# Tables, x blocks and reloads issued in another order, and the head output ahead of the outer products, in a two-layer retention and gated-MLP step

### What does this kernel compute?

```python
def _retention_block(q, k, v, s0, lg):          # q, k after rotary (cos and sin)
    scores = einsum('bihd,bjhd->bhij', q, k) * decay
    o = einsum('bhij,bjhe->bihe', scores, v)
    o = o + einsum('bihd,bhde->bihe', q, s0) * cross
    k_dec = k * exp((L - 1 - idx) * lg)
    s1 = exp(L * lg) * s0 + einsum('bjhd,bjhe->bhde', k_dec, v)
    return o, s1
# y = (silu(g) * normalize(o) * gn_gain) @ w_out
```

### What does the change do?

Five things are put in another order; nothing is added or taken away.

- In each chunk TensorE's head output (`ret_out`, into PO) comes before the sample's outer product (`outer`, into X and Y).
- SyncE issues the tables of unit `n + 1` in chunk 0 of unit `n`, ahead of that chunk's state load, and not in chunk 2 behind it.
- GpSimd issues x of block 3 at chunk 0 of unit 2 (`g = 4`), and not at chunk 2 of unit 1; slabs 3, 4 and 5 go out at `g` = 6, 7, 8 and not 4, 5, 6.
- The reload of a gated chunk is issued ahead of the store of x1, and the loads that set up layer 2 (`wsT`, `bsp`, `causal`) one or two passes of the loop later.
- The sample's bf16 copy on ScalarE goes ahead of that of chunk 12 of x1, and its transposes on TensorE, and their copy on VectorE, one pass later.

```diff
 # TensorE
                     if g >= 0:
+                        ret_out(g)
                         outer(g)
-                        ret_out(g)
...
-                if tc == 14:
+                if tc == 15:
                     take(('strn', 'x', 0), Z)
                     pe.wait_ge(sxb_act, 1)
                     transposes(Z, xsb, 8, NS, strn_full)
 # ScalarE
+                if tc == 13:
+                    act.wait_ge(sln_dve, 1)
+                    act.activation(xsb[:], Rs[:], AF.Copy).then_inc(sxb_act, 1)
                 x1_bf16(tc - 1)
...
-                if tc == 13:
-                    act.wait_ge(sln_dve, 1)
-                    act.activation(xsb[:], Rs[:], AF.Copy).then_inc(sxb_act, 1)
                 x1_T(tc - 2)
 # VectorE
-                if tc == 14:
+                if tc == 15:
                     dve.wait_ge(strn_full, strn_no[('x', 0)] + 1)
                     dve.tensor_copy(XTs[:], v3(bankb[Z][:, 0:8 * NS], 8)).then_inc(strn_dve, 1)
 # GpSimd
-                    if n == 1 and c in (0, 2):
-                        load_x(2 + c // 2)
-                    if n == 2 and c < 3:
-                        load_slab(3 + c)
+                    if n in (1, 2) and c == 0:
+                        load_x(n + 1)
+                    if g in (6, 7, 8):
+                        load_slab(g - 3)
 # SyncE
+                    if c == 0 and n + 1 < NU:
+                        load_cs(n + 1)
                     load_state(g + 3)
...
-                    if c == 2 and n + 1 < NU:
-                        load_cs(n + 1)
...
                     if n == NU and c > 0:
+                        load_gated(c + 2)
                         store_R(c - 1)
-                        load_gated(c + 2)
...
+                load_gated(tc + 2)
                 store_R(tc - 1)
-                load_gated(tc + 2)
-                if tc == 4:
+                if tc == 5:
                     store_gated(NG - 2)
                     store_gated(NG - 1)
+                if tc == 6:
                     sp.wait_ge(po_full, NG)
                     sp.dma_start(out=wsTf[:], in_=v3(di['wsT'], 8)).then_inc(set_ld, 16)
```

### What does the profiler show before the change?

One profiled execution on the slowest core, in us unless ns is written; L12 is line 12 of the kernel. 1 busy time (PEld: TensorE's weight loads), 2 busy tenths in 40 slices (PEclk: granted clock), 3 DMA queues, 4 the chain that ended last, 5 costly groups with the idle time before them and its releaser, 6 DMA issues.

```text
span 1163.5 us, 20793 instructions; the slowest of 8 cores (1147.9 to 1163.5 us)
## 1 busy us (share of the span) xinstructions
PE 1090.7 (94%) x5866; PEld 498.2 (43%) x5866; DVE 778.9 (67%) x1191; ACT 455.8 (39%) x665; POOL 523.1 (45%) x708
## 2 busy tenths in 40 slices
PE   3977999999999999999989899999999999999996
PEld 1333444444444444444434344444444444444443
DVE  1445677677777667767767875755567759755687
ACT  0543565655555555554422243333310233333200
POOL 4254656766576657664422210533332107543322
PEclk9998999999999999999999899999999999999998
DMA  9999686658766686579796559733335533822232
GB/s 152 211 211 210 199 230 192 199 168 210 211 205 181 190 223 184 187 215 246 244 273 188 163 116 176 162 67 70 70 71 177 135 73 63 191 56 58 74 110 110
DMA packets 72285, 188.28 MB, mean 162 GB/s; under 512 B 7104, under 2 KB 15648, under 8 KB 65728
## 3 DMA queue, kind: packets, MB, share of 16 engines
q1 hardware_dynamic: 46272, 98.73, 28.4%
q0 software_dynamic: 8496, 54.66, 27.2%
q10 hardware_dynamic: 17408, 33.56, 7.6%
HBM read 180.57 MB, written 61.01 MB: 208 GB/s over the span
## 4 chain that ended last, share of the span: by engine, by line
PE 76%; DMA 8%; DVE 5%; issue 4%; POOL 3%; ACT 2%; SPq 1%; DVEq 0%; POOLq 0%; ACTq 0%
PE ps L666 18%; PE ps L543 15%; PE ps L637 8%; PE ps L424 8%; PE ps L436 7%; PE ps L426 7%; DMA sb_XT<-xT 3%; DMA sb_sinb<-sinT 2%; PE ps L473 2%; PE ps L507 2%; PE ps L468 1%; PE ps L407 1%; PE ps L648 1%; DMA sb_gTi<-gscr 1%; PE ps L460 1%
## 5 line engine op out<-in xcount | busy, mean ns | idle before, releaser
L666 PE MATMUL ps<-sb_XT,sb_slab 128*128 128x512 bf16 x1024 | 230.8, 379 | 1.3 <-DVE sb_tanh L1195 1.3
L666 PEld LDWEIGHTS ps<-sb_XT,sb_slab 128*128 128x128 bf16 x1024 | 97.7, 98 | 108.9 <-issue 1.7
L1402 POOL TENSOR_TENSOR sb_YT<-sb_gelu,sb_mixt 128x512 bf16<-128x512 f32 x64 | 81.3, 1270 | 134.2 <-DVE sb_mixt L1184 134.2
L424 PE MATMUL ps<-sb_XT,sb_slab 128*128 128x512 bf16 x512 | 122.5, 383 | 16.5 <-DMA sb_XT<-xT 15.1
L426 PE MATMUL ps<-sb_slab,sb_XT 128*128 128x512 bf16 x512 | 125.1, 390 | 4.4 <-DMA sb_slab<-w 4.4
L543 PE MATMUL ps<-sb_slab,sb_gTi 128*128 128x512 bf16 x512 | 117.7, 388 | 5.6 <-DMA sb_gTi<-gscr 5.6
L436 PE MATMUL ps<-sb_slab,sb_XT 128*128 128x512 bf16 x512 | 120.9, 379 | 0.0
L1283 POOL TENSOR_TENSOR sb_gt<-sb_on,sb_sg 128x512 bf16<-128x512 f32 x64 | 81.3, 1270 | 72.9 <-ACT sb_on L731 61.6
L637 PE MATMUL ps<-sb_slab,sb_XT 128*128 128x512 bf16 x512 | 111.3, 379 | 0.0
L543 PE MATMUL ps<-sb_slab,sb_YT 128*128 128x512 bf16 x512 | 111.2, 379 | 0.0
L725 ACT ACTIVATE sb_s1b<-sb_stu 128x1024 bf16<-128x1024 f32 x64 | 67.6, 1056 | 92.7 <-DVE sb_stu L927 92.7
(11 more groups left out here) (155 smaller groups left out, 1801.3 us busy)
## 6 DMA issues: line engine op xcount, KB each, us to landing
sb_slab<-w POOLq DMA_DIRECT2D x47, 1024.0 KB, 12.6
sb_stu<-st SPq DMA_DIRECT2D x64, 512.0 KB, 5.1
ss<-sb_stu ACTq DMA_DIRECT2D x64, 512.0 KB, 6.0
gscr<-sb_gTo SPq DMA_DIRECT2D x64, 128.0 KB, 5.0
sb_gTi<-gscr SPq DMA_DIRECT2D x16, 512.0 KB, 6.6
sb_R<-x SPq DMA_DIRECT2D x16, 512.0 KB, 7.9
x1scr<-sb_R SPq DMA_DIRECT2D x16, 512.0 KB, 3.9
sb_R<-x1scr SPq DMA_DIRECT2D x16, 512.0 KB, 4.3
```

The source lines that it names most:

```text
L424: ins = pe.matmul(pt, col[s % 6][:, i, k, :], XT[:, b, k, :], start=(k == 0), stop=(k == 7))
L666: ins = pe.matmul(pt, col[sl % 6][:, t, k, :], XT[:, 2 * hf + bl, k, :], start=(k == 0), stop=(k == 7))
L1402: pool.tensor_tensor(YT[:, 4 * u[1] + u[2], 512 * u[3]:512 * u[3] + 512], gelu[q % 3][:], mixt[q % 2][:], ALU.mult).then_inc(yt_pool, 1)
```

### What were the times without the change?

| what | value |
| --- | --- |
| time, median of 3 (lowest to highest) | 1172.01 us (1171.97 to 1346.22) |
| profiled execution, its own time | 1165.47 us |
| its span, core 1, the slowest | 1163.5 us |
| span of core 3, core 6, core 5 (the shortest) | 1162.0, 1160.4, 1147.9 us |
| TensorE busy (PE) | 1090.7 us, 94% |
| VectorE, GpSimd, ScalarE busy | 67%, 45%, 39% |
| chain that ended last: PE, DMA, DVE | 76%, 8%, 5% |
| on core 3: TensorE's matmul of line 446 waiting for a state's update on VectorE | 3.8 us, once, at 108 us |
| longest wait of TensorE on cores 1, 0 and 5: x of block 1 | 13.4, 15.2, 13.8 us |

### What happened to the run time?

The kernel now needs 1.1% less time.

The changed kernel takes 1156.22 us (median of 4 executions, 1155.0 to 1159.02) against 1171.99 us. The ratio is 0.9893 with a 95% interval of 0.9863 to 0.9924, so 0.0107 x 1172 = 12.5 us are gone, 9 to 16 by the interval; the two medians lie 15.8 us apart, inside it too. In the profiled executions the slowest core went from 1163.5 (core 1) to 1153.7 us (core 6), and the mean span of the eight cores from 1157.0 to 1147.9 us.

What follows compares the result with a forecast made beforehand. TensorE was taken as busy 94% of the span, so only its idle time and low clock could be won. The terms 8 + 5 + 6 + 1 = 20 us took 1172 to 1152 us, range 1139 to 1166.

Steps and rivals of the forecast that it cites:

- the likelier case: Whole kernel: time within 2% of the kernel before, chance 0.59, against 0.36 for faster by over 2%.
- The reload's term: Layer 1's gated reload no longer queues behind x1's store and set-up loads: up to 5.6 us, 5 counted with its clock.
- that stall should go: TensorE's early wait for the scores, behind the late sine table, ends: 13 + 4 us on core 1, 8 counted.
- the last flushes may take some back; I count 6: Sample's copy earlier, transposes later: 4.6 us plus part of 3.6 us of clock; VectorE's normalization close behind, so 6 counted.
- The head output ahead of the outer products: In each chunk on TensorE it fills a short wait for the state, may meet one for the normal: 1 us.
- The way to a slower kernel: TensorE waits some 15 us for block 3, head output 0.5 us in 64 chunks: about 1187 us; slower by over 2%, 0.05.

### Why was the prediction right in its range and wrong in its terms?

The time lies inside the range, 1156 us where 1152 was forecast, and the kernel is faster by less than 2%, the likelier case. But 12.5 us are gone and not 20, and the sum of 20 us was made of terms that missed in both directions. On the mean core the early order of tables, x and slabs came to 2 us where 8 were counted, the reloads to 7 where 5 were, the move of the sample's copy to 0.3 where 6 were, and the head output ahead of the outer products to -0.5 where 1 was: 9 in all. That the time still fell into the range is in part luck, since one term too small made up for two too large.

**The main cause is the order of SyncE's reloads.** From the end of the sample state's addition in chunk 60 to the end of layer 1's eighth normalization, the mean core went from 80.8 to 73.4 us, four fifths of what its span lost. With that order alone put into the kernel before, this stretch took 73.6 us, and the cores 0 to 3 took 1153.9 us in place of 1160.5, 6.6 +- 0.9 less. On core 1 the reload that TensorE had waited 4.2 us for was issued 9.7 us before it was wanted and took 13.8 us to land; in the changed kernel it was issued 14.4 us before its use and took 10.9. The whole gain needs both parts of the order: the gated reload ahead of x1's store gives 1.7 us there, the set-up loads later 2.9, both together 7.2. With the reload alone put first, the wait only moved to the next reload, which went out behind the set-up loads. How much of the whole time is the early order's is less sure: alone it made the same four cores faster by 6.3 +- 2.0 us, though the stretch that it acts on lost only 2 to 3 in the traces.

**The reload's term was too small.** The prediction took the wait for the gated tile, 5.6 us on core 1, as the most there was, and counted 5 with its clock. The stretch gave 7.4. The wait's row leaves out two things: a block behind the wait ran at the lower clock for part of its 32 matmuls (8.75 us, not 7.07: 1.7 us), and VectorE waited for the loads of x in the same queue (6.6 us in total on core 1 before, 1.5 after). From 570 to 612 us the granted clock was 0.92 to 0.96 on seven of the eight cores before, and 1.00 on all eight after; the stall ahead is what it fell behind, from 2.4 to 1.2 GHz for part of the stretch. The Trainium skill says the same of the cause, on its page "TensorE: Matmul & The Clock Gate", Part 1: a gate on the array's clock halves it when TensorE has been idle. The trace agrees.

**The step "that stall should go", counted as 8 us, failed.** The prediction took it that core 1's stall at the sine table goes once the tables are issued earlier and x of block 3 and three slabs of 1 MB leave the crowded stretch. The stall did end, on all eight cores. But in the profile before only core 1 had it at length, 12.9 us; six of the other cores already waited 3.2 to 5.0 us for a sample's state instead, and the later slabs kept that wait alive: after, seven cores waited 4.0 to 7.6 us for one. A state's load issued at 93.6 us landed after 31.68 us, and chunks 8 to 10 stalled in place of 5 to 9. From chunk 3 to chunk 15 the mean core took 101.2 us before and 99.4 after, and about 3 us less over seven traces. With the slabs of the changed kernel issued one in three chunks, no core waited between chunk 3 and chunk 13 (74.8 us on every core, 81.4 in the changed kernel), which shows that the slabs are what keeps a stall there. The Trainium skill states why the issuing engine doesn't help, on its page "DMA: Bandwidth & Descriptors", section "Issuing engines are not separate DMA queues": transfers issued by SyncE, ScalarE and GpSimd run on the same 16 DMA engines and interleave. The trace agrees: slabs from GpSimd's queue delayed states of SyncE's, at a DMA share of 1.01. The prediction had named this as a reason to count less; for the mean core it still counted too much. For the slowest core, which sets the metric, it came closer, since the longest way from chunk 3 to 15 fell from 108.5 us or more to about 103. Whether the tables' new place or the later slabs ended the old stall was not separated.

**The step "the last flushes may take some back; I count 6" failed in size.** This was the sample's copy issued ahead of the next chunk's, and TensorE's transposes of x1's last blocks (the flushes) behind it. They took nearly all of it. TensorE's wait of 4.6 us for the sample's copy became 5.0 us of waits for the bf16 copy of the last two blocks, which follows VectorE's normalization. VectorE had waited for TensorE only once there, 1.9 us on core 1, and this is about what the blocks up to the sixteenth normalization won (70.0 us before, 68.6 after). Behind the new wait the clock fell on five of eight cores, and the next stretch, up to layer 2's first mixing, grew from 60.1 to 61.2 us. With the copy put back the way from chunk 60 to that first mixing took 203.6 us on cores 0 to 3, in place of 203.0. A wait ahead of a chain that ends on another engine is worth what that chain gives.

**The head output ahead of the outer products, counted as 1 us, gave none.** Chunk 15 to chunk 60 took 355.9 us before and 356.4 after. On core 1 between 180 and 540 us TensorE's idle time ahead of the outer product went from 6.9 to 0.3 us, while its waits ahead of the state update for the decayed keys went from 4.2 to 7.1, those of the head output for the normalized head from 1.4 to 2.8, and 3.8 us of waits for the sample's copies on VectorE came up. The order inside a chunk moved the idle time to other rows and did not shorten the stretch.

**The way to a slower kernel** (TensorE waiting some 15 us for block 3 of x, issued later) didn't come up: from 70 to 180 us of the changed kernel TensorE waited for x or for a slab on none of the eight cores. The other half of it was 0.5 us of waiting for the head output in each of 64 chunks; on core 1 such waits came to 2.8 us in all between 180 and 540 us. Its time of 1187 us doesn't follow from these prices either: 15 us and 64 times 0.5 us are 47 us, and with them 1172 becomes 1219, or 1208 with the 11 us counted for the reloads and the copy taken off.

### What carries over to other kernels?

Follow a wait past the row that names it: ask which engine ends the stretch, and count only what that engine's own chain gives back. When transfers are taken out of a crowded stretch, add up the bytes of the stretch that they go to, since a stall moved by two chunks can cost nearly as much (here the mean core still lost 6.6 us to it); space them by what the DMA engines have to spare. In a queue issued in program order, look at everything ahead of an urgent reload: taking out one of two obstacles may show only a part (here 1.7 or 2.9 us of 7.2).

### What was not expected of the hardware?

In one execution of one program, with the same work on each core, the early stretch took 95.8 us on one core and 108.5 on another, while the 45 chunks behind it took 355.8 to 356.4 us on all eight. The DMA engines can be equally busy and move less: from 580 to 595 us on core 1 their share was 0.99 at 232 GB/s before and 0.99 at 290 GB/s after. What made the difference in these GB/s was not tried.
